# FFN2 gate and up: one product of 512 columns for both token halves of the split

## The edit

The high and low parts of the tokens (hhi, hlo) now lie side by side in one tile, `both_h`. In FFN2, for gate and up, the high part of a weight block multiplies both in one product of 512 columns, whose result fills a whole bank: the part with hhi in columns 0 to 255, that with hlo in columns 256 to 511. The low part of the weight times hhi is a product of 256 columns added to the first half. The gate now takes two banks (GB and SB_). The two halves of a bank are added when read: ACT copies the second half to SBUF, DVE adds the first half to it. For the gate, silu follows that sum; for up, the product with silu does. The first step of each FFN2 keeps separate products for the gate. FFN1 is unchanged.

```diff
--- before.py
+++ after.py
@@ -96,8 +96,8 @@
         xs = sb("xs", [P, TT, D])
         xn = sb("xn", [P, TT, D])
         hTf = sb("hTf", [P, KT, S])
-        hhi = sb("hhi", [P, KT, S], F32R)
-        hlo = sb("hlo", [P, KT, S], F32R)
+        both_h = sb("both_h", [P, KT, 2, S], F32R)
+        hhi, hlo = both_h[:, :, 0, :], both_h[:, :, 1, :]
         gate = sb("gate", [P, D])
         room = sb("room", [P, 24, S])
         sqr = sb("sqr", [P, 2, S])
@@ -157,6 +157,7 @@
         score = acc
         silu = eb[:, 0:2 * S]
         guf = eb[:, 2 * S:4 * S]
+        gsum = eb[:, 4 * S:6 * S]
         zf = hTf[:, :, :].rearrange("p k s -> p (k s)")
         z0 = zf[:, 0:GRP * S].rearrange("p (h s) -> p h s", h=GRP)
         z1 = zf[:, GRP * S:GRP * (S + P)].rearrange("p (h s) -> p h s", h=GRP)
@@ -216,6 +217,9 @@
         out_done = sem("out_done")
 
         g_done = sem("g_done")
+        glow_ready = sem("glow_ready")
+        gsum_ready = sem("gsum_ready")
+        ulow_ready = sem("ulow_ready")
         silu_ready = sem("silu_ready")
         u_done = sem("u_done")
         gu_ready = sem("gu_ready")
@@ -478,9 +482,20 @@
                 base = turn(l, U_FFN[which])
                 n = i + nth(l, 2 * NF, which * NF)
                 act.wait_ge(g_done, n + 1)
-                act.activation(silu, GB[:, :], ACT.Silu).then_inc(silu_ready, 1)
-                split_hi(2, i + base)
+                if which == 1:
+                    for ft in range(2):
+                        last = act.activation(gsum[:, ft * S:(ft + 1) * S], (GB, SB_)[ft][:, S:2 * S], ACT.Copy)
+                    last.then_inc(glow_ready, 1)
+                    split_hi(2, i + base)
+                    act.wait_ge(gsum_ready, i + (l * NF + 1))
+                    act.activation(silu, gsum, ACT.Silu).then_inc(silu_ready, 1)
+                else:
+                    act.activation(silu, GB[:, :], ACT.Silu).then_inc(silu_ready, 1)
+                    split_hi(2, i + base)
                 for ft in range(2):
+                    if which == 1:
+                        act.wait_ge(u_done, n * 2 + ft + 1)
+                        act.activation(guf[:, ft * S:(ft + 1) * S], (UB0, UB1)[ft][:, S:2 * S], ACT.Copy).then_inc(ulow_ready, 1)
                     act.wait_ge(gu_ready, n * 2 + ft + 1)
                     act.activation(guhi[:, ft * S:(ft + 1) * S], guf[:, ft * S:(ft + 1) * S], ACT.Copy).then_inc(guhi_ready, 1)
                     if after is not None:
@@ -875,11 +890,25 @@
 
                 dve.wait_ge(hi_full[2], i + (base + 1))
                 dve.tensor_tensor(wlo[2][:, 0:D], raw[2][:, 0:D], whi[2][:, 0:D].bitcast(F32), ALU.subtract)
-                dve.wait_ge(silu_ready, n + 1)
+                if which == 1:
+                    dve.wait_ge(glow_ready, i + (l * NF + 1))
+                    for ft in range(2):
+                        last = dve.tensor_tensor(gsum[:, ft * S:(ft + 1) * S], (GB, SB_)[ft][:, 0:S], gsum[:, ft * S:(ft + 1) * S], ALU.add)
+                    last.then_inc(gsum_ready, 1)
+                else:
+                    dve.wait_ge(silu_ready, n + 1)
                 for ft in range(2):
                     cut = slice(ft * S, (ft + 1) * S)
-                    dve.wait_ge(u_done, n * 2 + ft + 1)
-                    dve.tensor_tensor(guf[:, cut], silu[:, cut], (UB0, UB1)[ft][:, 0:S], ALU.mult).then_inc(gu_ready, 1)
+                    if which == 0:
+                        dve.wait_ge(u_done, n * 2 + ft + 1)
+                        dve.tensor_tensor(guf[:, cut], silu[:, cut], (UB0, UB1)[ft][:, 0:S], ALU.mult).then_inc(gu_ready, 1)
+                    else:
+                        dve.wait_ge(ulow_ready, i * 2 + (l * 2 * NF + ft + 1))
+                        dve.tensor_tensor(guf[:, cut], (UB0, UB1)[ft][:, 0:S], guf[:, cut], ALU.add)
+                        dve.drain()
+                        if ft == 0:
+                            dve.wait_ge(silu_ready, n + 1)
+                        dve.tensor_tensor(guf[:, cut], silu[:, cut], guf[:, cut], ALU.mult).then_inc(gu_ready, 1)
                     dve.wait_ge(guhi_ready, n * 2 + ft + 1)
                     dve.tensor_tensor(gulo[:, cut], guf[:, cut], guhi[:, cut].bitcast(F32), ALU.subtract).then_inc(gulo_ready, 1)
                     if ft == 0:
@@ -1145,6 +1174,23 @@
                 pe.matmul(ps, l_hi, r_lo, start=False, stop=False)
                 return pe.matmul(ps, l_lo, r_hi, start=False, stop=last)
 
+            def by_both(ps, wh, wl):
+
+                for k in range(KT):
+                    pe.matmul(ps[:, :], wh[:, k, :], both_h[:, k, :, :].rearrange("p a s -> p (a s)"), start=k == 0, stop=False)
+                    last = pe.matmul(ps[:, 0:S], wl[:, k, :], hhi[:, k, :], start=False, stop=k == KT - 1)
+                return last
+
+            def by_high_apart(l, n, ps, wh, wl):
+
+                for k in range(KT):
+                    pe.matmul(ps[:, 0:S], wh[:, k, :], hhi[:, k, :], start=k == 0, stop=False)
+                    pe.matmul(ps[:, 0:S], wl[:, k, :], hhi[:, k, :], start=False, stop=k == KT - 1)
+                wait_low(l, n)
+                for k in range(KT):
+                    last = pe.matmul(ps[:, S:2 * S], wh[:, k, :], hlo[:, k, :], start=k == 0, stop=k == KT - 1)
+                return last
+
             def sum_ada(ready, slots, bank, at_=0, sums=acc):
 
                 pe.wait_ge(acc_ready, ready)
@@ -1215,20 +1261,30 @@
                     last = pe.matmul(ps, wh[:, k, :], hlo[:, k, :], start=False, stop=k == KT - 1)
                 return last
 
-            def ffn_step(l, which, i, is_last):
+            def ffn_step(l, which, i, is_last, is_first=False):
                 use = i + turn(l, U_FFN[which])
                 n = i + nth(l, 2 * NF, which * NF)
                 pe.wait_ge(split_done[0], use + 2)
                 wh, wl = chunk_cols(whi[0]), chunk_cols(wlo[0])
                 for ft in range(2):
-                    last = by_high(l, 2 * which, GB[:, ft * S:(ft + 1) * S], wh[:, :, ft * P:(ft + 1) * P], wl[:, :, ft * P:(ft + 1) * P])
+                    cut = slice(ft * P, (ft + 1) * P)
+                    if which == 0:
+                        last = by_high(l, 2 * which, GB[:, ft * S:(ft + 1) * S], wh[:, :, cut], wl[:, :, cut])
+                    elif is_first:
+                        last = by_high_apart(l, 2 * which, (GB, SB_)[ft], wh[:, :, cut], wl[:, :, cut])
+                    else:
+                        last = by_both((GB, SB_)[ft], wh[:, :, cut], wl[:, :, cut])
                 last.then_inc(g_done, 1)
                 pe.wait_ge(split_done[1], use + 2)
                 wh, wl = chunk_cols(whi[1]), chunk_cols(wlo[1])
                 for ft in range(2):
-                    for k in range(KT):
-                        last = three((UB0, UB1)[ft][:, 0:S], wh[:, k, ft * P:(ft + 1) * P], wl[:, k, ft * P:(ft + 1) * P],
-                                     hhi[:, k, :], hlo[:, k, :], k == 0, k == KT - 1)
+                    cut = slice(ft * P, (ft + 1) * P)
+                    if which == 1:
+                        last = by_both((UB0, UB1)[ft], wh[:, :, cut], wl[:, :, cut])
+                    else:
+                        for k in range(KT):
+                            last = three((UB0, UB1)[ft][:, 0:S], wh[:, k, cut], wl[:, k, cut],
+                                         hhi[:, k, :], hlo[:, k, :], k == 0, k == KT - 1)
                     last.then_inc(u_done, 1)
                 if is_last:
 
@@ -1267,7 +1323,9 @@
                     if b == 3:
                         wait_high(l, 2 * which)
                     pe.matmul(DB[b][:, :], zero16[:, :], zero16[:, :].unsqueeze(1).to_broadcast([P, HALF // P, P]), start=True, stop=False)
-                with pe.Fori(0, NF - 1) as i:
+                if which == 1:
+                    ffn_step(l, which, 0, False, True)
+                with pe.Fori(which, NF - 1) as i:
                     ffn_step(l, which, i, False)
                 ffn_step(l, which, NF - 1, True)
```

## The computation

```python
def swiglu(h, w_gate, w_up, w_down):
    g = jnp.einsum('bsd,df->bsf', h, w_gate)
    u = jnp.einsum('bsd,df->bsf', h, w_up)
    return jnp.einsum('bsf,fd->bsd', jax.nn.silu(g) * u, w_down)
...
    h = modulate(rms_norm(x, norm_ffn2[l]), sh3, sc3)
    x = x + 0.5 * g3 * swiglu(h, w_gate2[l], w_up2[l], w_down2[l])
```

## The kernel as it stood

| what | value |
|---|---|
| median of 3 runs | 1210.51 us (1203.61 to 1218.06) |
| the profiled execution's own time | 1222.61 us |
| its span in the profile | 1220.9 us |
| PE busy | 1160.7 us, 95% |
| DVE busy | 873.5 us, 72% |
| ACT busy | 526.2 us, 43% |
| chain that ended last, PE's share | 80% |
| chain that ended last, DVE's and ACT's share | 10% and 4% |

### One profiled run, no edit

One profiled execution on the slowest core, in us unless ns is written; L12 is line 12 of the kernel. 1 busy time (PEld: TensorE's weight loads), 2 busy tenths in 40 slices (PEclk: granted clock), 3 DMA queues, 4 the chain that ended last, 5 costly groups with the idle time before them and its releaser, 6 DMA issues.

```text
span 1220.9 us, 20259 instructions
## 1 busy us (share of the span) xinstructions
PE 1160.7 (95%) x7856; PEld 1067.7 (87%) x7856; DVE 873.5 (72%) x1294; ACT 526.2 (43%) x665; POOL 64.6 (5%) x79
## 2 busy tenths in 40 slices
PE   6899999999999789999989999999999987999998
PEld 6899999989888679999979899998989866999996
DVE  7688888878865686667677887888886467655445
ACT  2244333444564344333453344335456535334432
POOL 2011100100000000000000111100000000000000
PEclk9999999989996989999989999999999878999999
DMA  9789899934511647777756998894642143765561
GB/s 306 242 287 307 302 314 318 322 119 149 172 53 53 206 130 241 248 255 247 251 194 207 319 317 297 294 354 153 205 150 75 53 151 125 240 195 163 170 210 70
DMA packets 160369, 258.35 MB, mean 212 GB/s; under 512 B 8366, under 2 KB 127278, under 8 KB 160320
## 3 DMA queue, kind: packets, MB, share of 16 engines
q1 hardware_dynamic: 140739, 182.25, 45.5%
q0 software_dynamic: 19584, 75.50, 18.5%
HBM read 256.56 MB, written 1.05 MB: 211 GB/s over the span
## 4 chain that ended last, share of the span: by engine, by line
PE 80%; DVE 10%; ACT 4%; DVEq 2%; DMA 2%; issue 1%; ACTq 0%; POOL 0%; POOLq 0%
PE bank L1144 16%; PE bank L1145 16%; PE bank L1146 16%; PE bank L1211 7%; PE bank L1212 7%; PE bank L1215 7%; DVE wlo L763 2%; PE bank L1411 2%; DMA ada<-in_w_ada_dram 2%; PE bank L1162 2%; DVE room L721 1%; DVE acc L721 1%; PE bank L1330 1%; ACT whi L438 1%; PE bank L1392 1%
## 5 line engine op out<-in xcount | busy, mean ns | idle before, releaser
L438 ACT ACTIVATE whi<-raw 128x2048 fp32r<-128x2048 f32 (+1 forms) x174 | 321.3, 1850 | 33.8 <-DMA raw<-in_w_gate_dram 17.8
L763 DVE TENSOR_TENSOR wlo<-raw,whi 128x2048 fp32r<-128x2048 f32 (+2 forms) x130 | 281.4, 2197 | 24.8 <-ACT whi L438 23.7
L1144 PE MATMUL bank<-hhi,whi 128*128 128x256 f32 (+1 forms) x1008 | 288.3, 286 | 0.0
L1145 PE MATMUL bank<-hlo,whi 128*128 128x256 f32 (+1 forms) x1008 | 286.1, 284 | 0.0
L1146 PE MATMUL bank<-hhi,wlo 128*128 128x256 f32 (+1 forms) x1008 | 286.0, 284 | 0.0
L1144 PEld LDWEIGHTS bank<-hhi,whi 128*128 128x128 f32 (+1 forms) x1008 | 193.7, 192 | 2.5 <-issue 2.3
L1145 PEld LDWEIGHTS bank<-hlo,whi 128*128 128x128 f32 (+1 forms) x1008 | 193.7, 192 | 0.5 <-issue 0.5
L1146 PEld LDWEIGHTS bank<-hhi,wlo 128*128 128x128 f32 (+1 forms) x1008 | 193.6, 192 | 0.0
L1211 PE MATMUL bank<-hhi,whi 128*128 128x256 f32 x736 | 186.6, 290 | 0.0
L1212 PE MATMUL bank<-hhi,wlo 128*128 128x256 f32 x736 | 185.5, 288 | 0.0
L481 ACT ACTIVATE eb<-bank 128x512 f32<-128x512 f32 x44 | 26.3, 597 | 367.5 <-PE bank L1215 367.5
(11 more groups left out here) (196 smaller groups left out, 1395.0 us busy)
## 6 DMA issues: line engine op xcount, KB each, us to landing
ada<-in_w_ada_dram POOLq DMA_DIRECT2D x68, 1024.0 KB, 5.9
raw<-in_w_gate_dram SPq DMA_DIRECT2D x44, 1024.0 KB, 5.9
raw<-in_w_up_dram SPq DMA_DIRECT2D x44, 1024.0 KB, 7.2
raw<-in_w_down_dram SPq DMA_DIRECT2D x44, 1024.0 KB, 6.6
raw<-in_w_in_dram SPq DMA_DIRECT2D x28, 1024.0 KB, 5.8
raw<-in_w_out_dram SPq DMA_DIRECT2D x8, 512.0 KB, 3.3
raw<-in_w_out_dram SPq DMA_DIRECT2D x4, 1024.0 KB, 5.5
LG<-in_b_ada_dram SPq DMA_DIRECT2D x6, 512.0 KB, 8.1
```

What stands on the lines that cost most here:

```text
L438: last = act.activation(dst, src, ACT.Copy)
L763: last = dve.tensor_tensor(dst, src, hi.bitcast(F32), ALU.subtract)
L1144: pe.matmul(ps, l_hi, r_hi, start=first, stop=False)
L1145: pe.matmul(ps, l_hi, r_lo, start=False, stop=False)
```

## On the chip

| what | before | after |
|---|---|---|
| median | 1209.43 us (4 runs, 1203.61 to 1218.06) | 1281.09 us (4 runs, 1274.80 to 1284.20) |
| profiled execution, its span | 1222.61, 1220.9 us | 1278.96, 1277.3 us |
| PE busy | 1160.7 us, 95% | 1174.7 us, 92% |
| DVE busy, ACT busy | 873.5, 526.2 us | 910.8, 552.9 us |
| chain that ended last: PE, DVE, ACT | 80%, 10%, 4% | 67%, 13%, 12% |

The account below looks back on a forecast made before the run. TensorE, running without a gap in FFN2, was taken to bound the kernel. A step grows by 1.8 + 0.65 - 0.2 = about 2.2 us, 22 steps by some 48 us, giving 1258 us, range 1243 to 1274.

Parts of the forecast that it names:

- The direction: Whole kernel: slower by over 1% was given 0.90, within 1% 0.06, faster by over 1% 0.04.
- the growth of a step: Each FFN2 step grows by 1.8 + 0.65 - 0.2 = about 2.2 us; 22 steps by some 48 us.
- the first wait: Before the first block's down products in FFN2, TensorE waits about 1.8 us a step for the product's low part.
- the second: Before the second block's down products, TensorE, through the first block at 10.1 us, waits another 0.65 us.
- saved by merging: FFN2 gate and up: merged products save TensorE 0.2 us a step, only about 4 us over 22 steps.
- The first block's low part: Low part of the gate-up product, end of the ACT and VectorE chain: ready 7.2 us after the gate's end, before 4.9.
- the second block's: Low part ready near 10.7 us, as ACT's split of the next gate chunk (1.9) precedes the copy of up's low half.
- the lower granted clock: New gaps on TensorE might bring a lower granted clock, making the result worse than forecast; no size given.
- The strongest case against: FFN2 additions overlap with what the up products leave free: no wait, only TensorE's saving, 1206 us; no separate chance given.
- 0.65 us of slack: Before the change, the low part was ready at 4.9 us and the down products began at 5.55.

## Review

### Why the prediction missed by its size and held in its cause

Main cause: the additions and copies that the split result needs stand one behind the other between the end of the gate products and the first down product, and PE waits for them. With these additions alone and all products as before, a step took 19.66 us and the kernel 1.0403 times the time of before; with the merged products alone, nothing added, a step took 16.71 us and the ratio was 0.9899. Before, a step takes 17.10 us (a step is 256 hidden features of FFN2; there are 22 in all). The change also puts a drain of DVE between the addition and the product with silu. It stayed in every variant that adds, so its own share was not measured; the idle time before that product is at most 0.15 us.

- The direction was right: slower had been given 0.90. The forecast was 1258 us with a range to 1274; the measured median is 1281.09, above it.
- The step that failed is the growth of a step: 1.8 us for the first wait, 0.65 for the second, less 0.2 saved by merging, "about 2.2 us", and 22 steps by some 48. It measured 2.4 us at full clock (19.5 against 17.10) and 2.58 to 2.74 in mean (19.68 and 19.84), that is 22 x 2.66 = 58 us.
- The waits themselves were worked out well, by going through both engines' fixed orders with durations of the trace. The first block's low part was forecast at 7.2 us after the gate's end and came at 7.27; the second block's, forecast at 10.7, came at 10.75. What the waits cost was sized too small: PE was idle for 1.71 us before the first block, but its first product started 1.87 us late, and the one behind it 0.10 us later again.
- The other part of the step's growth is the lower granted clock, which the forecast named as a danger but gave no time. Behind a wait of 1.81 us the clock fell to 0.50 and products of 512 columns came 0.43 us apart instead of 0.234, for about 3 us. Six of 20 steps had such a fall and took 20.3 to 20.4 us against 19.5 for the others, some 5 us together; in a second trace of the changed kernel it was four of 20. With waits of at most 1.60 us it is 1.00 in all steps of both FFN2.
- The saving of the merged products was sized too small, 0.2 against 0.39 us a step, which works the other way. In the changed kernel about half of it shows: with the additions alone a step took 19.66 us, and with both parts, where the clock did not fall, 19.5. The reading of it is that the gate's products end sooner and start the chain sooner, while the up products run beside the chain, so that quicker ones only lengthen the wait, from 1.60 to 1.71 or 1.81 us.
- The strongest case against, that the added work overlaps with what PE leaves free and the kernel comes to 1206 us, did not happen, nearly all of it for the fixed order. With the gate's sum put ahead of the down chunk's low part, the same work took 17.8 us a step (ratio 1.0122); with up's second copy ahead of a split as well, 17.36 us (1.0050); the merged products alone would have given 16.71.
- The mis-sized step alone would not have carried the kernel out of the range: 1210.5 + 58 is about 1269 us. The steps explain 58 of the 68 to 72 us measured at first (0.0565 x 1209 = 68; medians 71.7 apart). In a second comparison the changed kernel took 1264.86 us, inside the forecast range, against 1215.72, ratio 1.0457. So which side of 1274 us the median fell on was in part chance.
- The remaining 10 us or so are most likely scatter outside FFN2. Two traces with the same slow stretches of token mixing, one of each kernel, differ by 56.4 us in span, of which the 20 step intervals are 53.1. The unchanged kernel was traced at spans of 1220.9 and 1205.6 us, with the granted clock at 0.53 and at 1.00 in one 20 us stretch of layer 1's token mixing; the changed one at 1277.3 and 1266.9, with 0.50 and 1.00 in a stretch of layer 2's. The four executions behind 1281.09 us had mean granted clocks of 0.949 to 0.954; of the four behind 1264.86 three had 0.962 to 0.966 and one 0.951. What sets these stretches was not shown, and for the first set of the kernel before no mean clock is on record.

### What to carry to other kernels

Saving work on the engine that bounds a kernel pays only if the readers of its result still finish in the time the next products leave them: before moving a sum from PE's bank to ACT and DVE, lay out both engines' instructions in program order and find when the last one ends against when PE wants it. Here 0.65 us of slack met 2.4 us of added chain. If such a chain is needed, put its links ahead of bulk work that nobody waits for yet; two moves gave back all but 0.26 us of a step's growth, though not the 0.39 us that the merging saves alone. And price a wait of PE above its idle time, with a further term if the granted clock may fall behind it (here 0.87 us a fall).

### What the runs showed of the hardware

- A product of 512 columns and one of 256, in turn, took together 0.347 us (the median with nothing added; up to 0.350 in the other traces), less than the 0.234 + 0.120 of products among their like.
- The granted clock fell behind short waits that came once a step. Two traces of the changed kernel have 20 waits of 1.81 or 1.82 us and 20 of 1.71. Behind ten of the longer ones it fell to 0.50 for about 3 us, behind none of the shorter ones, and behind none of 20 waits of 1.60 us with the additions alone. Why only half of the longer ones had a fall, and whether their length is what decides, is left open.
- The first product behind a wait of PE is followed by the next after 0.34 us instead of 0.234, even where it was only 0.25 us late.
- The unchanged kernel's spans differed by 15 us between two traces, and the whole of it lay in front of FFN2 of layer 1; 9.4 us arose in the last 80 us before it, where the granted clock was 0.53 in one trace and 1.00 in the other for a stretch of 20 us.
